# Normalising attention probabilities with a diagonal operand, and two squares summed by matmul, in a two-layer decoder step

## The edit

In the attention VectorE no longer scales the probabilities by the reciprocal of their sum. ScalarE multiplies the identity by the reciprocals, which gives a diagonal matrix, and TensorE multiplies the unscaled probabilities by it in an ordinary matmul where it transposed them before. The reciprocal is kept in four slots instead of two. Of the squares of the second half at the change of layer, tiles 6 and 7 are no longer added by GpSimd: `token_sums` reads them as two further terms that accumulate in PSUM. Two orders change as well: ScalarE takes the first product of chunk 1 ahead of the sample rows of chunk 0, and VectorE makes the second set of token scales ahead of `rope(0, 1)`.

```diff
 def square_direct(norm, h, k):
-    return (norm, h) == (4, 1) and k in (4, 6)
+    return k in {(4, 1): (4, 6), (5, 1): (KD - 2, KD - 1)}.get((norm, h), ())
...
-        rsum = sb("rsum", [P, P_SLOTS]); rinv = sb("rinv", [P, 2])
+        rsum = sb("rsum", [P, P_SLOTS]); rinv = sb("rinv", [P, P_SLOTS]); diag_inv = [sb(f"diag_inv{i}", [P, P]) for i in range(2)]
...
-        def direct_square(k):
+        def direct_square(norm, k):
+            if norm == 5:
+                return sqr[(k + 1) % 2][:, 0:span(1)]
             return p1_at(LAST - 3 + (k == 6))
...
             def token_sums(h):
 
-                for t in ((0, 1), (2, 3))[h]:
-                    last = mm(ps[:, 6 + h, t:t + 1], ssum[:, token_cols(t)], ones[:, 0:1], start=True, stop=True)
+                terms = [ssum[:, HALVES[h]]]
+                if now[0] and h:
+                    for k in (KD - 2, KD - 1):
+                        pe.wait_ge(sq_ready, past(sq_ready) - PER_LAYER["sq_ready"] + square_number(now[0] - 1, 5, 1, k)[0])
+                        terms.append(direct_square(5, k))
+                ends = len(terms) - 1
+                for e, t in enumerate(((0, 1), (2, 3))[h]):
+                    for n, a in enumerate(terms):
+                        last = mm(ps[:, 6 + h, t:t + 1], a[:, e * P:(e + 1) * P], ones[:, 0:1], start=(n == 0), stop=(n == ends))
                 for q4 in range(0, P if h else 0, 32):
-                    last = mm(ps[q4:q4 + NB, 6 + h, NT:TILES], ssum[:, SEQ:TOK], ones[:, 0:1], start=True, stop=True)
+                    for n, a in enumerate(terms):
+                        last = mm(ps[q4:q4 + NB, 6 + h, NT:TILES], a[:, 2 * P:2 * P + NB], ones[:, 0:1], start=(n == 0), stop=(n == ends))
                 last.then_inc(tok_mm, 1)
...
                 if 3 <= i < NT * NH + 3:
                     j = i - 3
-                    pe.wait_ge(p_ready, past(p_ready) + j + 1)
+                    pe.wait_ge(diag_ready, past(diag_ready) + j + 1)
...
                     for m in range(j // NH + 1):
-                        last = nc.tensor.transpose(ps[:, 2 + j % 2, m * P:(m + 1) * P], p_sb[j % P_SLOTS][:, m * P:(m + 1) * P], idn[:])
+                        last = mm(ps[:, 2 + j % 2, m * P:(m + 1) * P], p_sb[j % P_SLOTS][:, m * P:(m + 1) * P], diag_inv[j % 2][:], start=True, stop=True)
                     last.then_inc(pt_mm, 1)
...
                 elif square_direct(norm, h, k):
-                    dst = direct_square(k)
+                    if norm == 5:
+                        act.wait_ge(sq_used, past(sq_used) + added - (KD - 1 - k))
+                    dst = direct_square(norm, k)
...
                     act.wait_ge(p_exp, up(p_exp))
+                if 2 <= i < NT * NH + 2:
+                    j = i - 2
+                    act.wait_ge(rinv_ready, past(rinv_ready) + j + 1)
+                    nc.scalar.activation(diag_inv[j % 2][:], idn[:], ACT.Copy, scale=rinv[:, j % P_SLOTS:j % P_SLOTS + 1]).then_inc(diag_ready, 1)
+                    act.wait_ge(diag_ready, up(diag_ready))
...
-                for i in range(2, TILES):
-                    evacuate(0, i)
+                evacuate(0, 2)
+                evacuate(0, 3)
                 take_p1(1)
+                evacuate(0, NT)
                 evacuate(1, 1)
...
                 if 1 <= i <= NT * NH:
                     j = i - 1
-                    n, c = (j // NH + 1) * P, j % 2
                     dve.wait_ge(p_exp, past(p_exp) + j + 1)
-                    v.reciprocal(rinv[:, c:c + 1], rsum[:, j % P_SLOTS:j % P_SLOTS + 1]).then_inc(dve_step, 1)
-                    dve.wait_ge(dve_step, up(dve_step))
-                    p = p_sb[j % P_SLOTS][:, 0:n]
-                    v.tensor_scalar(p, p, rinv[:, c:c + 1], None, ALU.mult).then_inc(p_ready, 1)
-                    dve.wait_ge(p_ready, up(p_ready))
+                    if j >= P_SLOTS:
+                        dve.wait_ge(diag_ready, past(diag_ready) + j - P_SLOTS + 1)
+                    v.reciprocal(rinv[:, j % P_SLOTS:j % P_SLOTS + 1], rsum[:, j % P_SLOTS:j % P_SLOTS + 1]).then_inc(rinv_ready, 1)
+                    dve.wait_ge(rinv_ready, up(rinv_ready))
...
                 rope(0, 0)
-                rope(0, 1)
                 if l:
                     token_scales(1)
+                rope(0, 1)
```

More of the change, by code:

```diff
@@ L246 @@
     f22_ready=16, f21_ready=16, f12_ready=16, rtok_ready=2, rope_done=25, wx_ready=1, comb_done=12, bias_ready=3,
-    ssc_read=1, sbias_ready=1, smx_ready=2, sp_ready=2, om_ready=2, att_read=32, p_ready=32, gate_ready=5,
+    ssc_read=1, sbias_ready=1, smx_ready=2, sp_ready=2, om_ready=2, att_read=32, rinv_ready=32, diag_ready=32, gate_ready=5,
     kbd_ready=4, attm_ready=8, sbd_ready=4, qtd_ready=3, o_read=5, gvar_ready=5, b_ready=5, sret_ready=1, sopart=1,
@@ L250 @@
     c12_ready=24, ft_ready=64, c11_dve=4, dn_ready=16, knew_done=8, gain_ready=5, osq_ready=5,
-    pads_ready=2, sq_used=54, s_ready=96, kidx_in=256, gains_in=32, state_in=16, out_ki=32, out_k=32, out_v=32,
+    pads_ready=2, sq_used=52, s_ready=96, kidx_in=256, gains_in=32, state_in=16, out_ki=32, out_k=32, out_v=32,
     out_r=48, bounce=64, bounce_o=16, w_slot0=208, w_slot1=208, w_slot2=224, w_slot3=224, c_slot0=128, c_slot1=128,
@@ L487, in build @@
         p_exp = sem("p_exp")
-        p_ready = sem("p_ready")
+        rinv_ready = sem("rinv_ready")
+        diag_ready = sem("diag_ready")
         pt_mm = sem("pt_mm")
@@ L779, in last_stats @@
                     pe.wait_ge(sq_ready, layer * PER_LAYER["sq_ready"] + square_number(layer, 4, 1, k)[0])
-                    last = mm(bank, ones[:], direct_square(k), start=False, stop=(k == 6))
+                    last = mm(bank, ones[:], direct_square(4, k), start=False, stop=(k == 6))
                 last.then_inc(stat_mm, 1)
```

## The program it belongs to

```python
def rmsnorm(x, g):
    y = x * lax.rsqrt(jnp.mean(x * x, axis=-1, keepdims=True) + EPS)
    return y * g

def sparse_attend(q, kg, vg, valid):
    s = jnp.einsum('bthd,btkhd->bthk', q, kg) * (HEAD_DIM ** -0.5)
    s = jnp.where(valid[:, :, None, :], s, -jnp.inf)
    p = jax.nn.softmax(s, axis=-1)
    return jnp.einsum('bthk,btkhd->bthd', p, vg)

def trunk_layer(x, l, ...):
    h = rmsnorm(x, g_mix_pre[l])
    qa, ka, va, qi, ki, wi, qb, kb, vb, gb = project_mixers(h, w_in[l], pos)
    a = mixer_a(qa, ka, va, qi, ki, wi)          # dense scores, top-k mask, sparse_attend
    b, S = retention_mixer(qb, kb, vb, gb, s0, g_ret[l])
    m = jnp.concatenate([a, b], axis=-1) @ w_out[l]
    x = x + rmsnorm(m, g_mix_post[l])
    f = jnp.square(jax.nn.relu(rmsnorm(x, g_ffn_pre[l]) @ w_up[l])) @ w_down[l]
    return x + rmsnorm(f, g_ffn_post[l])
```

## The kernel as it stood

| | |
|---|---|
| median of 3 runs | 1544.49 us (1543.09 to 1544.61) |
| the profiled execution, its own time | 1544.89 us |
| its span | 1543.1 us, 22165 instructions |
| TensorE matmul busy | 1526.8 us (99%) |
| TensorE weight load busy | 1187.7 us (77%) |
| VectorE busy | 853.2 us (55%) |
| ScalarE busy | 461.5 us (30%) |
| GpSimd busy | 484.9 us (31%) |
| chain that ended last, by engine | TensorE 89%, VectorE 7%, ScalarE 2%, issue 1% |

### Its profile

One profiled execution on the slowest core, in us unless ns is written; L12 is line 12 of the kernel. 1 busy time (PEld: TensorE's weight loads), 2 busy tenths in 40 slices (PEclk: granted clock), 3 DMA queues, 4 the chain that ended last, 5 costly groups with the idle time before them and its releaser, 6 DMA issues.

```text
span 1543.1 us, 22165 instructions
## 1 busy us (share of the span) xinstructions
PE 1526.8 (99%) x8150; PEld 1187.7 (77%) x8150; DVE 853.2 (55%) x1724; ACT 461.5 (30%) x1069; POOL 484.9 (31%) x418
## 2 busy tenths in 40 slices
PE   8999999999999999999999999999999999999998
PEld 6556766688888888888865467667888888888887
DVE  6797896846652013332588979958466510133335
ACT  5322466125321003310253125551352300132101
POOL 0004301024653424344320052010347433244361
PEclk9999999999999999999999999999999999999999
DMA  6417311024332122212233272112143322322211
GB/s 210 157 55 246 110 56 55 8 81 140 134 111 104 58 110 82 83 59 105 66 104 109 86 243 83 56 57 80 35 140 133 109 82 78 114 82 82 83 55 56
DMA packets 52812, 150.42 MB, mean 97 GB/s; under 512 B 8250, under 2 KB 29506, under 8 KB 39394
## 3 DMA queue, kind: packets, MB, share of 16 engines
q1 hardware_dynamic: 45778, 140.52, 26.5%
q10 hardware_dynamic: 6928, 8.50, 1.6%
HBM read 139.79 MB, written 9.02 MB: 96 GB/s over the span
## 4 chain that ended last, share of the span: by engine, by line
PE 89%; DVE 7%; ACT 2%; issue 1%; DMA 0%; POOL 0%; SPq 0%; DVEq 0%; ACTq 0%; POOLq 0%
PE ps L1240 47%; PE ps L893 13%; PE ps L838 10%; PE ps L1178 7%; PE ps L1048 2%; PE ps L1038 2%; PE ps L813 1%; DVE x_feat L2074 1%; PE ps L1025 1%; PE ps L800 1%; DVE s_sb L2072 1%; DVE arena L2151 1%; PE ps L906 1%; PE ps L950 1%; DVE s_sb L2070 1%
## 5 line engine op out<-in xcount | busy, mean ns | idle before, releaser
L1240 PE MATMUL ps<-arena,wring 128*128 128x256 f32 (+1 forms) x1280 | 285.8, 382 | 0.3 <-DVE arena L2158 0.3
L1240 PEld LDWEIGHTS ps<-arena,wring 128*128 128x128 f32 x1280 | 243.0, 190 | 37.7 <-DVE arena L2158 1.1
L838 PE MATMUL ps<-wring,h_feat 128*128 128x512 f32 (+1 forms) x432 | 190.5, 580 | 0.0
L2520 POOL TENSOR_TENSOR wring<-wring,arena 128x512 f32<-128x512 f32 (+1 forms) x48 | 78.7, 1640 | 344.5 <-PE ps L1240 321.2
L1240 PE MATMUL ps<-h_feat,wring 128*128 128x256 f32 (+1 forms) x768 | 176.8, 382 | 1.0 <-DVE arena L2158 1.0
L1240 PEld LDWEIGHTS ps<-h_feat,wring 128*128 128x128 f32 x768 | 145.8, 190 | 23.3 <-DVE arena L2158 1.8
L838 PEld LDWEIGHTS ps<-wring,h_feat 128*128 128x128 f32 x432 | 77.9, 190 | 72.6 <-issue 68.1
L1240 PE MATMUL ps<-mix,wring 128*128 128x256 f32 (+1 forms) x512 | 120.1, 382 | 0.0
L1240 PE MATMUL ps<-arena 128*128 128x264 f32 x512 | 119.2, 386 | 0.0
L1178 PE MATMUL ps<-mix,wring 128*128 128x256 f32 (+1 forms) x512 | 115.0, 383 | 0.0
L2503 POOL TENSOR_TENSOR pt_sb<-pt_sb 128x256 f32<-128x256 f32 (+1 forms) x94 | 74.5, 792 | 121.3 <-ACT pt_sb L1335 118.4
(11 more groups left out here) (260 smaller groups left out, 2234.4 us busy)
## 6 DMA issues: line engine op xcount, KB each, us to landing
wring<-in_w_all SPq DMA_DIRECT2D x108, 1024.0 KB, 5.1
arena<-in_cache_k SPq DMA_DIRECT2D x32, 256.0 KB, 5.2
arena<-in_cache_v SPq DMA_DIRECT2D x32, 256.0 KB, 4.1
o_k_out<-arena ACTq DMA_DIRECT2D x2, 1024.0 KB
o_v_out<-arena ACTq DMA_DIRECT2D x2, 1024.0 KB
arena<-in_state SPq DMA_DIRECT2D x2, 1024.0 KB, 4.8
o_rets_out<-arena ACTq DMA_DIRECT2D x2, 1024.0 KB, 10.7
wring<-in_w_idx SPq DMA_DIRECT2D x3, 648.0 KB, 4.0
```

The source lines that it names most:

```text
L838: last = mm(ps[:, bank_of(c, i), 0:width], h_feat[:, k, token_cols(t)], wt, start=(k == 0), stop=(k == KD - 1))
L1240: last = mm(out, a[:, j, :], b, start=(opens(n) and j == 0), stop=(j == nk - 1), skip_group_check=True)
L2520: nc.gpsimd.tensor_tensor(dst, in0, in1, op).then_inc(s_ready, 1)
```

## Expected

The prediction took TensorE to set the time where the change acts and summed 1544.5 + 16 (products) + 3 (waits for the diagonal) - 1.8 (change of layer) to about 1561.5 us, slower, with a range of 1554 to 1568.

## Timing with the edit

Run time went up by 1.6%.

The changed kernel takes 1568.86 us (1568.15 to 1569.58), beside 1544.61 us for the kernel before on the same chip: the ratio is 1.0156, with a 95% interval of 1.0144 to 1.0167. It is slower by about 24.3 us. The range on record ended at 1568, 0.9 us short.

A forecast was written before the change was run, and what follows sets the result against it.

The forecast's parts named there:

- TensorE bounds, and VectorE's relief is worth little: Attention: TensorE is busy throughout and hardly waits, so relieving VectorE of 64 scaling passes is worth almost nothing.
- The price of a product: Attention: a diagonal product costs about 0.10 us more than a transpose; 160 over both layers, +16 us.
- The hop over ScalarE: Attention: TensorE waits for diagonals made behind ScalarE's exponential in a handful of places, shortened by VectorE's gain; +3 us in all.
- The place that the prediction named: Attention, where VectorE lags and the exponential starts only at 240.12: TensorE would stand for about 1.3 us.
- The change of layer: Change of layer: two waits go or may go, added matmul instructions cost some back; net -1.8 us.
- the wait for GpSimd: Change of layer: TensorE's 2.0 us wait for GpSimd's last sums goes.
- the first product's copy: Change of layer: the 0.7 us wait behind the copy of the first product may go.
- the further terms: Change of layer: eight more full-width matmul instructions and sixteen narrow ones cost about 0.9 us back.

## Afterwards

### Why the prediction was right in direction and short in size

**The main cause.** TensorE was the engine without slack, and each of the 160 transposes of 128x128 became an ordinary float32 matmul, which is two instructions where a transpose is one. With that one line changed in the kernel before, and nothing else, the kernel took 1566.1 us instead of 1544.6, +21.5 us of the 24.3; in its trace the 64 groups of products themselves take 20.7 us more. With that one line put back in the changed kernel it took 1549.2 us. The Trainium skill, Perfetto Trace Analysis, section Transposes, asks that a logical transposition use the transpose and not a standard matmul. Both runs agree with that rule.

**TensorE bounds, and VectorE's relief is worth little: right.** VectorE's busy time fell by 28.4 us and the span grew by 24.0. Three waits of TensorE for VectorE later in the layers are gone, of 0.65, 0.64 and 0.70 us, but only one of them is a return on that relief. The first, ahead of transposes of the retention's output, is still there when only the products are changed and gone whenever VectorE no longer scales. The other two are gone from the trace with only the products changed too, where VectorE scales as before, so its relief is not what removed them there.

**The price of a product: the step that failed.** The prediction said +0.10 us for each of 160, +16 us; the traces show 0.13 us for each, +21.2 us. It took 0.49 us for four transposes in the attention and 0.89 us for four products in the chunk states. Both numbers are right, but they are not of the same situation. What they differ in is whether the first weight load of the group has a lead, that is, starts earlier than the group's first matmul. The kernel before shows the transposes in both situations. TensorE's timeline, without and with a lead:

```profile
246.28 0.66 PE L1048 MATMUL ps<-idn,p_sb 128*128 128x128 f32 x4
246.77 1.89 PE L893 MATMUL ps<-wring,h_feat 128*128 128x256 f32 x8
248.50 0.60 PE L1048 MATMUL ps<-idn,p_sb 128*128 128x128 f32 x4
248.94 1.46 PE L893 MATMUL ps<-wring,h_feat 128*128 128x256 f32 x6
```

and the weight loads (PEld) of these two groups:

```profile
246.28 0.42 PEld L1048 LDWEIGHTS ps<-idn,p_sb 128*128 128x128 f32 x4 [0.17 <-issue]
...
248.28 0.58 PEld L1048 LDWEIGHTS ps<-idn,p_sb 128*128 128x128 f32 x4
```

At 246.28 the load starts with the first matmul: 0.49 us. At 248.28 it starts 0.22 us ahead of it: 0.44 us. The kernel after has the same pair, first the timeline, then the loads:

```profile
265.53 1.16 PE L1059 MATMUL ps<-diag_inv,p_more 128*128 128x128 f32 x8
266.52 1.89 PE L904 MATMUL ps<-wring,arena 128*128 128x256 f32 x8
268.25 1.05 PE L1059 MATMUL ps<-diag_inv,p_more 128*128 128x128 f32 x8
269.14 1.03 PE L904 MATMUL ps<-wring,arena 128*128 128x256 f32 x4
```

```profile
265.53 0.97 PEld L1059 LDWEIGHTS ps<-diag_inv,p_more 128*128 128x128 f32 x8 [0.17 <-issue]
...
268.04 1.08 PEld L1059 LDWEIGHTS ps<-diag_inv,p_more 128*128 128x128 f32 x8
```

Without a lead 0.99 us, with one 0.89. So like goes with like as 0.49 to 0.99, or 0.44 to 0.89; the prediction took 0.49 to 0.89. Nearly all groups of the attention have no lead: 58 of 64 in the kernel before, 62 of 64 in the changed one. They come behind the scores or the products with the values, both with weights that fill only half the array, or behind a wait for the diagonal.

The sizes in the two traces, start of the group to start of the next instruction, where the next is a matmul of 256 columns:

| transposes or products in the group | transposes | products |
|---|---|---|
| 1 | 0.16 | 0.33 |
| 2 | 0.27 | 0.55 |
| 3 | 0.38 | 0.77 |
| 4 | 0.49 | 0.99 |

A transpose costs 0.11 us and 0.05 a group; a product 0.22 us and 0.11 a group. The excess is 0.11 for each of 160 and some 0.05 for each of 64 groups: 21 us, and in the run with the products alone the groups took 20.7 us more. The Trainium skill, FP8 and Floating Point Precision, section TensorE Precision Notes, gives true float32 as four passes through the array. Worked out from that, as an estimate, 4 x 128 columns at the full 2.4 GHz, one a cycle, take 0.213 us. The trace's 0.22 us agrees; the records themselves show two instructions a product.

**The hop over ScalarE: the mechanism right, the size and the places not.** The prediction put +3 us on waits for the diagonal; the groups' starts show +4.6 us, 3.7 of them as idle time of TensorE. With the diagonal and the products the kernel took 1570.1 us, 4.0 us more than with the products alone, whose trace holds some 2 us at half clock, so the runs don't fix the size closer than that. The diagonal's pass took 0.40 us where 0.3 was assumed. The place that the prediction named, in the fourth query block, was to cost about 1.3 us and shows no wait at all in the trace after. ScalarE's timeline there:

```profile
249.26 0.72 ACT L1522 ACTIVATE p_sb<-s_sb,neg_mx 128x512 f32<-128x512 f32 x1
249.89 0.19 ACT L1522 ACTIVATION_READ_ACCUMULATOR p_sb<-s_sb,neg_mx 128x1 f32 x1
250.10 0.40 ACT L1529 ACTIVATE diag_inv<-idn,rinv 128x128 f32<-128x128 f32 x1
```

The diagonal is ready at 250.50 and TensorE takes it at 251.22. In the kernel before, this exponential stood 2.13 us until VectorE's maximum; here it has no such wait. The prediction read VectorE's lag from the trace before and allowed for the scaling that VectorE loses only as a discount on the total.

The longest wait is at the first head of each layer (0.99 us), where VectorE does a round of the top-k and three more passes between two pairs of maxima. ScalarE's timeline there:

```profile
168.88 0.40 ACT L1522 ACTIVATE p_more<-s_sb,neg_mx 128x128 f32<-128x128 f32 x1 [3.59 <-DVE neg_mx L1958]
169.19 0.19 ACT L1522 ACTIVATION_READ_ACCUMULATOR p_more<-s_sb,neg_mx 128x1 f32 x1
169.41 0.40 ACT L1529 ACTIVATE diag_inv<-idn,rinv 128x128 f32<-128x128 f32 x1
```

and TensorE's:

```profile
169.86 0.49 PE L1059 MATMUL ps<-diag_inv,p_sb 128*128 128x128 f32 x2 [0.99 <-ACT diag_inv L1529]
```

The diagonal of head 0 stands in ScalarE's order behind the exponential of head 2, and that waited 3.59 us for VectorE's maximum. The reciprocal of head 0 itself had been ready since 166.2 us.

**The change of layer: right as far as it went.** Forecast were -2.0 us for the wait for GpSimd, -0.7 for the first product's copy and +0.9 for the further terms, -1.8 in all; the traces show -2.21, -0.81 and +1.09, or -1.9. Left out was what the new orders cost at the end of chunk 0. ScalarE takes the sample rows out later, and TensorE then waits 0.5 us in each layer for their rotation ahead of the transposes, which moves the later work by 0.7 and 0.3 us. With this half of the change alone the kernel took 1543.4 us, 1.2 less than before, at the edge of the noise. That it is the order of the sample rows was read from the program and not tried apart; the other new order, of the token scales, does not occur in the first layer, where the wait is as long.

**What stays open.** The profiled execution of the changed kernel is 1.1 us late already at 20 us, before any changed work. The trace shows where: TensorE's first matmuls start 0.54 us apart, and from 8.6 us on 0.27 us apart in the kernel before, from 11.1 us on in the changed one. The trace's record of the granted clock, at 1.00, begins within 0.3 us of these two times. In the four experiments the step comes between 8.4 and 10.8 us, and with the attention changed alone it was as late as here. One profiled execution each can't tell whether that is chance. With 1.1 of 24.3 us it does not change which term was mis-sized.

### What to carry to other kernels

Folding a scale into a transposition turns the transpose into an ordinary matmul; in float32 that doubled TensorE's time for it (0.11 to 0.22 us for 128x128 here), so it pays only where TensorE has that time to spare. Price an instruction by start-to-start distances from one and the same situation: behind the same kind of neighbour, with or without a lead of the first weight load. A new pass in an engine's fixed order inherits every wait of the pass ahead of it, here an exponential for a head two steps later.

### What was not expected of the hardware

- In these traces a group of 128x128 matmuls whose first weight load starts together with it pays 0.05 us more as transposes (0.49 against 0.44 us for four) and 0.10 us more as float32 products (0.99 against 0.89 us). Over 64 groups the difference of the two came to 3 us.
- The recorded durations, 273 ns for a transpose and 275 ns for one instruction of a product, are two and a half times the step from one to the next (0.11 us), and they don't show that a product is two instructions and a transpose one.
- Behind the same wait of 2.05 us at the change of layer, TensorE's granted clock was 0.50 from 798.5 to 804.0 us with only the products changed, and 1.00 in the kernel before.
